# Expert tiles cut into four pieces of 32 slots in place of two of 64, with lane weights reloaded in halves

### What does this kernel compute?

```python
def moe_ffn(h, router_w, router_b, w_gate, w_up, w_down):
    ...
    grouped = probs.reshape(-1, N_EXPERT_GROUPS, EXPERTS_PER_GROUP)
    group_score = lax.top_k(grouped, TOP_K)[0].sum(-1)
    best = jnp.argmax(group_score, axis=-1)
    in_group = jnp.take_along_axis(grouped, best[:, None, None], axis=1)[:, 0]
    top_w, top_i = lax.top_k(in_group, TOP_K)
    top_w = top_w / jnp.sum(top_w, axis=-1, keepdims=True)
    ...
    for e in range(N_EXPERTS):
        hid = jax.nn.silu(t @ w_gate[e]) * (t @ w_up[e])
        y = y + combine[:, e:e + 1] * (hid @ w_down[e]).astype(F32)

def reference(...):
    ...
        x = x + g_m * mix
        h = rms_norm(x, norm_ffn_w[layer]) * (1 + sc_f) + sh_f
        x = x + g_f * moe_ffn(h, router_w, router_b, moe_w_gate[layer], moe_w_up[layer], moe_w_down[layer])
    return rms_norm(x, final_norm_w)
```

### What was edited?

Pieces have 32 slots (at most 79, kept as 80), lanes have 20 pieces, and a tile holds one piece of all four lanes, 20 tiles in all. Every matmul of gate-up and down is 32 columns wide, four column groups side by side. A lane has one set of weight buffers and is in use in every tile, so gate-up is reloaded in two halves: k 0 to 3 once TensorE has passed them in the tile (`moe_half`), k 4 to 7 at the end of the gate-up; down once the down of the tile is through. Lane 3 runs through its pieces backwards, so that it starts at the last expert. The gate-up weights of expert 0 (lane 0) and expert 15 (lane 3) are loaded once attention has ended, before the routing is known; the first tile loads them again only where the guess was wrong. Some scratch buffers of the router move to other regions so that these two loads have room.

```diff
-SUB = 64
+SUB = 32
 LANES = 4
 RUN = ((2 * T + NE * (SUB - 1)) // SUB + LANES - 1) // LANES
 SUBS = LANES * RUN
-TILES = 2 * RUN
+TILES = RUN
...
+            sp.wait_ge(sem("f_pv"), len(pairs))
+            sp.wait_ge(sem("fox_ss"), 2)
+            for c, e in ((0, 0), (3, NE - 1)):
+                sp.dma_start(wgu[c], A["gate_up"][e]).then_inc(sem("guessed_in"), 16)
...
             def load(t, j, r):
...
+                v = [sp.value_load(load_v[0:1, bass.ds(LANES * t + c, 1)], min_val=0, max_val=2 * NE - 1) for c in range(LANES)]
+                for half, (gate, used) in enumerate((("gu_a", "moe_half"), ("gu_b", "moe_gu"))):
+                    if isinstance(t, int) and t == 0:
+                        sp.wait_ge(sem("guessed_in"), 32)
                     else:
-                        sp.dma_start(wgu[s], w, cond=new[c]).then_inc(sem(f"gu_in{s}"), 16)
+                        sp.wait_ge(sem(used), t)
+                    for c in (1, 2, 0, 3):
+                        w = A["gate_up"][bass.ds(v[c] % NE, 1)].rearrange("o p k n -> (o p) k n")
+                        sp.dma_start(wgu[c][:, 4 * half:4 * half + 4], w[:, 4 * half:4 * half + 4], cond=v[c] // NE).then_inc(sem(gate), 16)
...
+            def load_down(t):
+                first = isinstance(t, int) and t == 0
+                v = [act.value_load((first_e if first else load_v)[0:1, bass.ds(c if first else LANES * t + c, 1)], min_val=0, max_val=2 * NE - 1) for c in range(LANES)]
+                if first:
+                    act.wait_ge(sem("gu_b"), 16 * LANES)
+                else:
+                    act.wait_ge(sem("moe_dn"), t)
+                for c in range(LANES):
+                    w = A["down"][bass.ds(v[c] % NE, 1)].rearrange("o p k n -> (o p) k n")
                     if first:
-                        act.dma_start(wdn[s], w).then_inc(sem(f"dn_in{s}"), 16)
+                        act.dma_start(wdn[c], w).then_inc(sem("dn_in"), 16)
                     else:
-                        act.dma_start(wdn[s], w, cond=new[c]).then_inc(sem(f"dn_in{s}"), 16)
...
+            turn_back = tot_[:, 0:2 * NT]
+            link(dve.tensor_scalar(turn_back, whole, -2.0, float(RUN - 1), ALU.mult, ALU.add))
+            link(dve.scalar_tensor_tensor(out=turn_back, in0=rest, scalar=float(3 * SUB), in1=turn_back, op0=ALU.is_ge, op1=ALU.mult))
+            link(dve.tensor_tensor(whole, whole, turn_back, ALU.add))
...
             def down(t, j, r):
                 pe.wait_ge(sem("hidT_ready"), t + 1)
-                for c in range(2):
-                    pe.wait_ge(sem(f"dn_in{2 * (j % 2) + c}"), 32 * r + 16 * (j // 2) + 16)
+                pe.wait_ge(sem("dn_in"), 16 * LANES * t + 16 * LANES)
                 if not (isinstance(t, int) and t == 0):
                     pe.wait_ge(sem("y_taken"), t)
                 for n in range(2):
                     for k in range(2):
-                        for c in range(2):
+                        for c in range(LANES):
                             mm = pe.matmul(bank(5 + n)[SUB * c:SUB * c + SUB], hidT[j % 2][:, k, SUB * c:SUB * c + SUB],
-                                           wdn[2 * (j % 2) + c][:, k, 512 * n:512 * n + 512], start=(k == 0), stop=(k == 1))
+                                           wdn[c][:, k, 512 * n:512 * n + 512], start=(k == 0), stop=(k == 1))
...
             def expert(t, j, r):
...
-                for c in range(2):
-                    pe.wait_ge(sem(f"gu_in{2 * (j % 2) + c}"), 32 * r + 16 * (j // 2) + 16)
+                if isinstance(t, int) and t == 0:
+                    pe.wait_ge(sem("guessed_in"), 32)
                 for k in range(KD):
-                    for c in range(2):
+                    if k % 4 == 0:
+                        pe.wait_ge(sem("gu_b" if k else "gu_a"), 16 * LANES * t + 16 * LANES)
+                    for c in range(LANES):
                         mm = pe.matmul(bank(j % 2)[SUB * c:SUB * c + SUB], rowT[j % 2][:, k, SUB * c:SUB * c + SUB],
-                                       wgu[2 * (j % 2) + c][:, k], start=(k == 0), stop=(k == KD - 1))
+                                       wgu[c][:, k], start=(k == 0), stop=(k == KD - 1))
+                    if k == 3:
+                        mm.then_inc(sem("moe_half"), 1)
                 mm.then_inc(sem("moe_gu"), 1)
```

More of the change, by code:

```diff
@@ L95 @@
     "act": "cact s5_dt s5_gate w_scaled rt_exp".split(),
-    "dve": "psum_zero norm_cols s5_ph s5_rot mod_cols s5_BA s5_CA kz_full s5_biased sssq s5_o cum_done efin rt_sub chosen expert_ready picks tok_set".split(),
+    "dve": "psum_zero norm_cols s5_ph s5_rot mod_cols s5_BA s5_CA kz_full s5_biased sssq s5_o cum_done efin rt_sub chosen expert_ready first_ready picks tok_set".split(),
     "pool": "mhalf_set rstd_x srstd a2_mul a2_ready".split(),
@@ L114 @@
 C_EPS = C_HEADS + P
-C_F = C_EPS + 1
+C_SUB = C_EPS + 1
+C_F = C_SUB + SUBS
 S5_PAR = 3 * S5_M + S5_G + 4 * S5_M * S5_C
@@ L133, in shape_constants @@
     c[:, C_EPS] = EPS
+    c[:, C_SUB:C_SUB + SUBS] = np.r_[np.arange(3 * RUN), np.arange(SUBS - 1, 3 * RUN - 1, -1)]
     m = np.zeros((P, len(NARROW), BLK // 2), np.int32)
@@ L302, in hybrid_trunk_layer @@
         h2T = [cut(ra, 4096 + D * i, KD, P) for i in range(2)]
-        sq2 = cut(ra, 8192, D)
-        parts = [cut(ra, 10240 + P * i, P) for i in range(2)]
+        sq2 = cut(re_, 5168, D)
+        parts = [cut(re_, 2048 + P * i, P) for i in range(2)]
         ssq2, rstd2, ssq3, rstd3 = little(NT), little(NT), little(NT), little(NT)
         branch = [cFox[:, 0], cFox[:, 1], cFox[:, 2], cS5[:, 0], cS5[:, 1], cHg[:, 0], cHg[:, 1], cHg[:, 2]]
[L308 to L312, removed]
+        rt = [rc[:, 4096 + P * i:4096 + P * (i + 1)] for i in range(12)]
+        rs_ = [rc[:, 5632 + 32 * i:5632 + 32 * (i + 1)] for i in range(12)]
+        thr = cut(rc, 6144, NE, T // SUB)
+        til = cut(rc, 6656, SUBS, NE)
+        sub_e, sub_new = cut(rc, 7936, SUBS), cut(rc, 8016, SUBS)
         slot_a, slot_b = little(NT, I32), little(NT, I32)
@@ L315, in hybrid_trunk_layer @@
         tok_l = little(TILES, I32)
[L316 to L323, removed]
+        load_v, first_e = re_[:, 6192:6192 + SUBS].bitcast(I32), re_[:, 6192 + SUBS:6192 + SUBS + LANES].bitcast(I32)
+        place = rd[:, 12288:12288 + NT * P].bitcast(BF16).rearrange("p (n s) -> p n s", s=P)
+        tile_is = cut(rd, 13312, 2 * NT, 32)
+        number = rd[:, 13824:14336].bitcast(BF16).rearrange("p (part n s) -> p part n s", part=2, s=32)
+        wgu = [cut(r_, o, KD, 2 * FF) for r_, o in ((ra, 6144), (ra, 0), (rd, 0), (rd, 6144))]
+        wdn = [cut(r_, o, 2, D) for r_, o in ((ra, 10240), (ra, 4096), (rd, 4096), (rd, 10240))]
         rows = [cut(rc, D * i, D) for i in range(4)]
@@ L400, in load @@
             def load(t, j, r):
[L401 to L408, removed]
-                for c in range(2):
[L410 to L413, removed]
-                    else:
-                        sp.dma_start(wgu[s], w, cond=new[c]).then_inc(sem(f"gu_in{s}"), 16)
+                v = [sp.value_load(load_v[0:1, bass.ds(LANES * t + c, 1)], min_val=0, max_val=2 * NE - 1) for c in range(LANES)]
+                for half, (gate, used) in enumerate((("gu_a", "moe_half"), ("gu_b", "moe_gu"))):
+                    if isinstance(t, int) and t == 0:
+                        sp.wait_ge(sem("guessed_in"), 32)
+                    else:
+                        sp.wait_ge(sem(used), t)
+                    for c in (1, 2, 0, 3):
+                        w = A["gate_up"][bass.ds(v[c] % NE, 1)].rearrange("o p k n -> (o p) k n")
+                        sp.dma_start(wgu[c][:, 4 * half:4 * half + 4], w[:, 4 * half:4 * half + 4], cond=v[c] // NE).then_inc(sem(gate), 16)
             each_tile(sp, load)
@@ L718, in take_part2 @@
                 act.copy(parts[i % 2], bank(6 + i % 2)[:, 0:P]).then_inc(sem("route_sb"), 1)
+            act.wait_ge(step("a2_ready"), nth("a2_ready"))
             for i in range(NT):
@@ L754, in gate @@
                     take_answer(t - 1, (j - 1) % 4, r if j else r - 1)
[L755 to L761, removed]
-                for c in range(2):
-                    s = 2 * (j % 2) + c
-                    w = A["down"][bass.ds(e[c], 1)].rearrange("o p k n -> (o p) k n")
+                    load_down(t)
+            def load_down(t):
[7 more added lines that the diff above has]
+                    w = A["down"][bass.ds(v[c] % NE, 1)].rearrange("o p k n -> (o p) k n")
                     if first:
-                        act.dma_start(wdn[s], w).then_inc(sem(f"dn_in{s}"), 16)
+                        act.dma_start(wdn[c], w).then_inc(sem("dn_in"), 16)
                     else:
-                        act.dma_start(wdn[s], w, cond=new[c]).then_inc(sem(f"dn_in{s}"), 16)
[L770 to L773, removed]
+                        act.dma_start(wdn[c], w, cond=v[c] // NE).then_inc(sem("dn_in"), 16)
+            act.wait_ge(step("first_ready"), nth("first_ready"))
+            load_down(0)
```

(11 more changed lines are left out.)

### What does the profiler show before the change?

How to read it: one execution, slowest core, us unless ns; L and a number is a source line. 1 busy time by engine, 2 the same in 40 slices (tenths; PEclk the granted TensorE clock), 3 DMA queues, 4 the chain that set the end, 5 groups by cost and what they waited for, 6 DMA issues and landing times.

```text
span 1156.4 us, 15455 instructions
## 1 busy us (share of the span) xinstructions
PE 993.2 (86%) x6084; PEld 509.3 (44%) x6084; DVE 450.0 (39%) x801; ACT 215.5 (19%) x410; POOL 123.8 (11%) x138
## 2 busy tenths in 40 slices
PE   3897999999999989799888999932699999999910
PEld 1686346545555444665556444421233333333300
DVE  5473110510114188958776222354122222122137
ACT  5210100011002230555564111110001000010011
POOL 1000200000000020300100122211000000000046
PEclk9899999999999999799999999965899999999965
DMA  9826841101101000006200000017877657647566
GB/s 387 283 71 208 196 127 38 55 2 54 54 1 55 0 2 2 3 1 257 109 1 1 19 37 37 37 55 303 371 273 304 239 196 294 240 175 300 211 220 252
DMA packets 47071, 158.11 MB, mean 137 GB/s; under 512 B 3178, under 2 KB 27770, under 8 KB 41507
## 3 DMA queue, kind: packets, MB, share of 16 engines
q1 hardware_dynamic: 32864, 98.09, 22.6%
q10 hardware_dynamic: 6628, 33.24, 7.5%
q0 software_dynamic: 7520, 25.95, 6.9%
HBM read 227.26 MB, written 21.23 MB: 215 GB/s over the span
## 4 chain that ended last, share of the span: by engine, by line
PE 79%; DVE 10%; DMA 3%; issue 3%; POOL 2%; ACT 2%; ACTq 0%; SPq 0%; DVEq 0%; POOLq 0%
PE psum L1404 18%; PE psum L1782 14%; PE psum L1701 10%; PE psum L1769 7%; PE psum L1400 7%; PE psum L1398 3%; PE psum L1616 2%; PE psum L1645 2%; PE psum L1757 2%; DMA region_d<-in_gate_up 2%; POOL region_a L521 2%; PE psum L1366 1%; PE psum L1658 1%; PE psum L1620 1%; DVE region_a L1002 1%
## 5 line engine op out<-in xcount | busy, mean ns | idle before, releaser
L1404 PE MATMUL psum<-region_b,region_c 128*128 128x512 f32 x480 | 211.2, 598 | 0.0
L1404 PEld LDWEIGHTS psum<-region_b,region_c 128*128 128x128 f32 x480 | 90.7, 191 | 111.6 <-issue 110.9
L1782 PE MATMUL psum<-region_d,region_c 128*64 128x512 f32 x384 | 87.2, 607 | 9.5 <-DMA region_d<-in_gate_up 9.5
L1782 PE MATMUL psum<-region_a,region_c 128*64 128x512 f32 x384 | 86.8, 605 | 0.9 <-ACT region_c L740 0.9
L1701 PE MATMUL psum<-region_c,region_d 128*128 128x512 f32 x192 | 86.9, 595 | 0.0
L1400 PE MATMUL psum<-region_c,region_b 128*128 128x384 f32 (+1 forms) x256 | 83.6, 489 | 0.0
L1278 DVE TENSOR_TENSOR region_d<-region_d,psum 128x256 f32<-128x256 f32 x24 | 10.1, 422 | 164.8 <-ACT region_d L750 164.8
L1400 PEld LDWEIGHTS psum<-region_c,region_b 128*128 128x128 f32 x256 | 48.5, 190 | 34.2 <-issue 0.2
L1272 DVE TENSOR_TENSOR region_c<-psum,region_e 128x1024 f32<-128x1024 f32 x24 | 29.4, 1225 | 71.4 <-PE psum L1769 71.4
L750 ACT ACTIVATE region_d<-psum 128x256 f32<-128x256 f32 x24 | 9.2, 383 | 253.8 <-PE psum L1782 253.8
L1701 PEld LDWEIGHTS psum<-region_c,region_d 128*128 128x128 f32 x192 | 35.9, 190 | 43.7 <-issue 43.5
(11 more groups left out here) (339 smaller groups left out, 1256.6 us busy)
## 6 DMA issues: line engine op xcount, KB each, us to landing
region_a<-in_gate_up SPq DMA_DIRECT2D x24, 2048.0 KB
region_d<-in_gate_up SPq DMA_DIRECT2D x24, 2048.0 KB
region_a<-in_down ACTq DMA_DIRECT2D x24, 1024.0 KB
region_d<-in_down ACTq DMA_DIRECT2D x24, 1024.0 KB
region_d<-in_ada_w SPq DMA_DIRECT2D x16, 1024.0 KB, 8.2
y_d<-region_c ACTq DMA_DIRECT2D x24, 512.0 KB, 2.7
region_c<-in_w_in SPq DMA_DIRECT2D x6, 1536.0 KB, 7.1
region_d<-in_x SPq DMA_DIRECT2D x4, 1024.0 KB, 10.4
```

The source lines that it names most:

```text
L1404: mm = pe.matmul(bank(u % WIN_BANKS), ring[:, k, m * P:(m + 1) * P], hT[:, k, 512 * h:512 * h + 512], start=(k == 0), stop=(k == KD - 1))
L1782: mm = pe.matmul(bank(j % 2)[SUB * c:SUB * c + SUB], rowT[j % 2][:, k, SUB * c:SUB * c + SUB], wgu[2 * (j % 2) + c][:, k], start=(k == 0), ...
```

### What were the times without the change?

| | |
|---|---|
| median of 3 | 1165.27 us (1161.39 to 1166.62) |
| profiled execution | 1158.23 us, span 1156.4 us |
| TensorE busy | 993.2 us (86%) |
| granted TensorE clock, mean | 0.941 |
| first gate-up matmul | 803.9 us |
| VectorE / ScalarE / GpSimd busy | 450.0 / 215.5 / 123.8 us |

### Faster or slower?

New time over old: 1.029, so slower.

The changed kernel takes 1199.7 us (median of 4, 1193.0 to 1203.2) where the kernel before takes 1164.1 us: a ratio of 1.029, with a 95% interval of 1.025 to 1.034. It is slower by 36 us, and 41 us faster was forecast. The profiled execution took 1203.2 us with a span of 1201.3 us, the longest of the four, so the two traces stand 45 us apart.

The account below looks back on a forecast made before the run. TensorE was taken to bound the expert stage. The terms -48 - 11 + 3 + 15 summed to -41 us, so 1124 us, likely between 1108 and 1150.

Parts of the forecast that it names:

- 20 tiles at 12.0 us each, -48 us: Expert stage: four column groups run at once, so a tile keeps its 12.0 us; four tiles fewer give -48 us.
- The first loads, -11 us: Expert stage's start: two first loads made ahead remove the second tile's 9.5 us wait and about 2 us at low clock.
- Longer routing tables, +3 us: VectorE ahead of the first tile: 80 pieces for 48 and 32 thresholds for 16 add about 3 us.
- The reloads, +15 us: Expert-stage weight loads: 15 changes in 19 transitions, three or four tiles where they stick out, 15 us in all.
- one window of 8.6 us: Expert-weight reloads: each load starts only when its lane's half is read, about 8.6 us before it is wanted again.
- a single change hides: Expert-stage reloads: one change takes 7.4 us at 427 GB/s over the tile and hides.
- some clock loss: Expert stage: lower clock behind tiles whose changes stick out, counted within the 15 us without a size of its own.
- How often changes coincide: Expert-stage tiles: three or four with two changes (3 to 6 us exposed) or three (by 10 us).
- The strongest way to the slower side: Expert-stage reloads: changes don't hide at all, 15 times 7.4 us is 111 us, time 1220 us; slower had chance 0.05.

### Why was the prediction wrong?

The kernel became 36 us slower, not 41 us faster, in the main because of one term: the reload of the expert weights was put at 15 us and costs 84 us, the difference between the changed kernel (1199.7 us) and the same one without reloads (1115.6 us). The larger part of it comes from the order of ScalarE's work around the down weights: with the down loads issued ahead of the answer's store, and nothing else changed, the kernel took 1150.7 us, 49 us less, and 1.0% faster than before the change.

- **20 tiles at 12.0 us each, -48 us: right.** The forecast was that four column groups of 32 would run side by side and leave the tile as long as before. A tile without a wait took 11.97 us, against 11.99 us before. Without reloads the expert stage took 249.5 us against 301.5 us before, which has the gain of the first loads in it too, and 8 us of loss at the last down (a wait of 6.2 us and the low clock behind it). The Trainium skill, "TensorEngine Tiling (Array Packing)", section "When to Use Tiling", gives fourfold column tiling for a free dimension of 32. The trace agrees: the four records of a step, 512 wide, start within 0.06 us of one another, and steps follow at 0.43 us, as with two groups of 64 before.
- **The first loads, -11 us: right.** The wait of 9.5 us in the second tile is gone, and from the first gate-up to the third it is 23.6 us where it was 33.8; no changed kernel waits for gate-up weights before 885 us.
- **Longer routing tables, +3 us: right.** From the count of the experts to the first gate-up it was 26.6 us and is 29.3 us.
- **The reloads, +15 us: wrong, and this is the step that failed.** The forecast gave the whole 3.1 MB of a change one window of 8.6 us, from the moment half of gate-up is read, and compared it with 3.1 MB at 427 GB/s, 7.4 us. From that it followed that a single change hides. But each part has a window of its own, and the two parts of a change don't go together: in the changed kernel's trace the gate-up halves of one change were issued at 844.7 and 848.0 us and landed in time, and its down at 869.7 us, beside the gate-up halves of another change. The down weights can be loaded only when down of the tile has ended, 8.4 us before they are wanted again (864.3 to 872.7 us). ScalarE used 5.4 us of it: 4.3 us on the answer, its store and four register reads, and 1.1 us on the skipped load of another lane and the registers of this one. That leaves 3.0 us for a load that took 7.8 us there, and 4.9 us with the gate-up reloads left out and the queues empty. So single changes waited too, 2.4 to 7.6 us each; they make seven of the nine waits ahead of down before the last tile's. The time to land was also taken as size over peak rate: at 427 GB/s the 1 MB of a down load is 2.5 us. And the sum doesn't follow from its own window: two changes in one tile would stick out by 14.8 - 8.6 = 6.2 us and three by 22.2 - 8.6 = 13.6 us, 26 us for the tiles that there were, with nothing for the clock.
- **What the waits do to the clock: far under-sized.** It stood in the 15 us as "some clock loss". In the changed kernel, behind a wait of 4.9 us ahead of down, the granted clock was 0.57 (895 to 902 us), so 1.2 GHz for the most part, and that down took 6.1 us in place of 3.64. Of the 84 us, 58.6 us are more waiting (64.8 us against 6.2 us without reloads), and 25 us are put down to records at the low clock: gate-up's busy time fell from 148.9 to 143.9 us and down's from 94.3 to 74.3 us when the reloads were left out.
- **How often changes coincide: right.** Tiles with two or three changes were expected three or four times; there are three (two, three and two changes). With the down loads issued early, waits and clock loss beyond the stage without reloads come to 277.1 - 249.5 = 28 us, mostly at those tiles: 15.4 of the 16.6 us of gate-up waits stand there. That is nearer to the 15 us than to 84.
- **The strongest way to the slower side was named with a wrong price.** It had every change exposed in full, 111 us, and 1220 us, with a chance of 0.05 for slower. Changes were exposed in part, down far more than gate-up, and 84 us was enough.
- **Not forecast: by the traces, about 10 us ahead of the expert stage.** Attention took 128.7 to 128.9 us in all five changed kernels, 124.8 us before. The largest piece of that is one wait of 2.4 us, with no releaser, ahead of an attention matmul (L1652), and a lower clock after it. That wait in the changed kernel, and the stretch from 563 us:

```profile
PE psum L1652 <- issue: 2.4, 1, 2.4
```

```profile
563.30:573.30 10.00, 7.54 (x44) 4.23 (x41) 6.99 (x11) 3.63 (x8) 1.22 (x1) 0.83 0.02 5
```

  The work of attention is unchanged, and no run took this apart, so its cause stays open. The rest, 2 to 7 us at the very start, varies from one execution to the next, and only one trace of the kernel before is at hand. Its execution took 1158.2 us, 6 us less than the median, and by medians the whole kernel lost 36 us, where by the traces the expert stage lost 32: so a large part of the 10 us may lie in that one trace.

What also stays open is how ScalarE's 5.4 us split in effect: the kernel with the order turned round took away the wait for the answer, the store and the register reads together. And no kernel loaded down into a second set of buffers, so what an early enough load would leave isn't known.

### What carries over to other kernels?

When weight buffers that rested every second tile come into use in every tile, write down for each buffer when its last reader ends, when its next reader starts, and everything that the issuing engine does in between. A transfer whose bytes fit the mean rate can still be late, because its issue sits behind a store or a register read on an in-order engine. Issue the loads that TensorE waits for ahead of the stores, and read their indices before the wait for the free buffer. Before a change is dropped for its time, take away its suspected cost: here two calls in the other order turned 2.9% slower into 1.0% faster.

### What did the runs show of the hardware?

- A 1 MB load needed 4.9 us from issue to landing with no other weights on the queues, and 7.8 us with gate-up halves on another engine's queue, one issued 0.6 us ahead of it and one 2.6 us behind. The Trainium skill, "DMA: Bandwidth & Descriptors", section "Issuing engines are not separate DMA queues", says that transfers of all issuing engines share the same 16 DMA engines and interleave. The traces agree: the 3 us are there only where gate-up is reloaded.
- A conditional load that is skipped isn't free for the engine that issues it: some 0.45 us of ScalarE's queue each (868.62 to 869.09 us in the chain of the changed kernel), and reading four expert numbers took 2.6 us (2.1 us when they were read ahead of the wait). It releases at once, though. Without reloads the last skip was followed by down within 0.2 us:

```profile
1057.07 0.03 issue
1057.10 0.06 DMA region_d<-in_down
1057.16 0.09 issue
1057.25 2.78 PE psum L1775 x10
```

- The length of a wait alone didn't tell what the clock did behind it. With down reloads alone, the down after waits of 2.03, 1.97 and 1.85 us took 3.64 us, and after waits of 2.95, 2.78 and 2.92 us it took 5.34 us; waits of 2.51 and 2.53 us were followed by 4.99 and 3.64 us. With the down loads issued first, though, the down after a wait of 3.02 us took 3.64 us, at a granted clock of 1.00. In the changed kernel, the one after 2.36 us took 5.24 us, with the clock at 0.50 in its first 2.8 us.
